# Grouped-query projection as three rounded products, with the head sums a tile ahead and the gates spread

**Profile.** The page is one execution under the profiler, slowest core; times in us unless marked ns, Lnnn a source line. Parts: engine busy times, 40 slices in busy tenths (PEclk is TensorE's granted clock), DMA queues, the critical chain, the costliest instruction groups (busy, mean ns, idle before and its releaser), DMA issues. The chain is left out here.

```text
span 2399.3 us, 36442 instructions
## 1 busy us (share of the span) xinstructions
PE 2247.4 (94%) x14536; PEld 1589.9 (66%) x14536; DVE 1291.8 (54%) x2418; ACT 942.4 (39%) x1939; POOL 307.1 (13%) x458
## 2 busy tenths in 40 slices
PE   6999999899999998989999999999999999889898
PEld 4656765685567776864866576657854777768657
DVE  3642764554656465583546247545645654855732
ACT  2422113553255265483224221135521652744721
POOL 0410001000100013022324000010011000220323
PEclk9999999999999999999999999999999999999999
DMA  7600100100020000113275001000001100002022
GB/s 241 243 36 29 57 18 1 55 2 15 13 67 2 4 5 7 37 37 133 79 254 224 29 1 57 19 32 24 2 15 38 42 2 6 4 7 72 2 88 88
DMA packets 75039, 124.93 MB, mean 52 GB/s; under 512 B 25778, under 2 KB 38962, under 8 KB 73332
## 3 DMA queue, kind: packets, MB, share of 16 engines
q1 hardware_dynamic: 73816, 121.64, 14.7%
q10 hardware_dynamic: 1056, 0.96, 0.2%
HBM read 105.38 MB, written 17.20 MB: 51 GB/s over the span
## 5 line engine op out<-in xcount | busy, mean ns | idle before, releaser
L666 PE MATMUL psum<-arena 128*32 128x128 f32 (+9 forms) x9392 | 1480.0, 388 | 57.4 <-issue 13.6
L666 PEld LDWEIGHTS psum<-arena 128*32 128x32 f32 (+3 forms) x9392 | 922.2, 150 | 540.3 <-issue 410.1
L670 PE MATMUL psum<-ident,arena 128*128 128x128 f32 (+1 forms) x2248 | 333.6, 278 | 67.3 <-ACT arena L1586 30.2
L1767 DVE TENSOR_TENSOR arena<-arena 128x32 f32<-128x32 f32 (+10 forms) x686 | 307.5, 494 | 111.2 <-ACT arena L1462 42.6
L670 PEld LDWEIGHTS psum<-ident,arena 128*128 128x128 f32 (+1 forms) x2248 | 252.2, 140 | 153.9 <-issue 103.4
L666 PE MATMUL psum<-k_parts,q_parts 96*128 96x384 f32 (+2 forms) x1000 | 268.9, 364 | 15.9 <-ACT arena L1497 4.7
L2061 DVE TENSOR_REDUCE st<-psum 128x1 f32<-128x1152 f32 (+1 forms) x144 | 177.9, 1237 | 55.2 <-PE psum L666 54.9
L2156 DVE TENSOR_REDUCE st<-psum 128x1 f32<-128x1152 f32 (+1 forms) x144 | 174.6, 1236 | 51.6 <-PE psum L666 51.3
L666 PEld LDWEIGHTS psum<-k_parts,q_parts 96*128 96x128 f32 (+1 forms) x1000 | 169.3, 192 | 34.2 <-issue 16.9
L1497 ACT ACTIVATE arena<-psum,st 128x1152 f32<-128x1152 f32 (+1 forms) x144 | 162.4, 1128 | 53.8 <-DVE st L2061 46.3
L1767 DVE TENSOR_TENSOR arena<-psum,arena 128x512 f32<-128x512 f32 (+2 forms) x104 | 57.2, 564 | 231.6 <-PE psum L666 231.6
(11 more groups left out here) (149 smaller groups left out, 1707.3 us busy)
## 6 DMA issues: line engine op xcount, KB each, us to landing
arena<-in_ada_w SPq DMA_DIRECT2D x12, 2048.0 KB, 8.7
arena<-in_w_in SPq DMA_DIRECT2D x10, 2048.0 KB, 8.3
arena<-in_x SPq DMA_DIRECT2D x18, 512.0 KB, 5.6
out_xs<-arena SPq DMA_DIRECT2D x18, 512.0 KB, 2.6
arena<-out_xs SPq DMA_DIRECT2D x18, 512.0 KB, 5.7
arena<-in_w_out SPq DMA_DIRECT2D x4, 2048.0 KB, 7.9
spectrum_kept<-arena SPq DMA_DIRECT2D x2, 2304.0 KB, 8.4
arena<-spectrum_kept SPq DMA_DIRECT2D x2, 2304.0 KB, 8.6
```

Of the source, the lines that this page charges most:

```text
L666: return nc.tensor.matmul(out, lhsT, rhs, start=start, stop=stop)
L670: return nc.tensor.transpose(out, src, ident[0:n, 0:n])
L1767: return nc.vector.tensor_tensor(out, a, b, op)
```

**Old kernel.**

| | us |
|---|---|
| median of 3 runs | 2402.87 (2402.76 to 2410.17) |
| the profiled execution's own time | 2401.12 |
| its span | 2399.3 |
| TensorE busy (matmuls) | 2247.4 (94%) |
| TensorE weight loads, beside the matmuls | 1589.9 (66%) |
| VectorE busy | 1291.8 (54%) |
| ScalarE busy | 942.4 (39%) |
| GpSimd busy | 307.1 (13%) |
| mean granted TensorE clock | 0.99 |

**Reference program.**

```python
def mixer(h, lp, layer_idx, ctx):
    b, n, _ = h.shape
    z = h @ lp['w_in']
    ...
    gq = rmsnorm(g_q.reshape(b, n, GQA_HEADS, GQA_HD), lp['gqa_q_norm'])        # 4 heads of 64
    gk = rmsnorm(g_k.reshape(b, n, GQA_KV_HEADS, GQA_HD), lp['gqa_k_norm'])     # 2 heads of 64
    gv = g_v.reshape(b, n, GQA_KV_HEADS, GQA_HD)
    ...
        gq = axial_rope(gq, row, col)
    ...
    o_gqa = gqa_blocks(gq.reshape(b, n, GQA_KV_HEADS, GQA_HEADS // GQA_KV_HEADS, GQA_HD), k_g, v_g).reshape(b, n, GROUP_W)
    ...
    o = jnp.concatenate([o_mla * jax.nn.silu(m_gate), o_gqa * jax.nn.silu(g_gate),
                         o_diff * jax.nn.silu(d_gate), o_hy * jax.nn.silu(hy_gate)], axis=-1)
    return o @ lp['w_out'], state
```

**Change tried.** The projection of tiles 2 to 8 is done from rounded parts: weights and tokens are each split into a rounded part (float32r, by ScalarE) and its rest (by VectorE), and three rounded products (high by high, high by low, low by high) take the place of one float32 product. The weights' high part is made at the end of the latent attention, their rest at the head of this stage; a token tile's rest is made three tiles ahead of the tile that VectorE norms. The sums of squares of tile i + 1 are taken ahead of the norming of tile i (`head_sums`, split off from `rstd`). Tile 2 is projected ahead of the tile loop, so that TensorE runs a tile further ahead, and three of the five gates move between the transposes of the last tiles.

```diff
--- before.py
+++ after.py
@@ -127,6 +127,11 @@
 ROPE_GQA = OT + 4 * TOK
 GAINS = ROPE_GQA + NT * 128
 ROPE_DIFF = (DQ + 128, SPLIT + 2 * 896)
+GQA_SPLIT = 2
+GQA_GATES = ((0, 0), (0, 1), (1, 0), (1, 1), (0, 2), (1, 2))
+GQA_W_HIGH = KB
+GQA_H_HIGH = (KB + 4096, TH["gqa"] + 1024)
+GQA_H_LOW = ((SPLIT + 2 * 896, SPLIT + 2 * 896 + 512), (TH["gqa"] + 2048, OT + 4 * TOK + 1792))
 CKEY_DIFF = SPLIT + 2 * 896 + NT * 128
 CKEY = {"gqa": GAINS + 384, "diff0": CKEY_DIFF, "diff1": CKEY_DIFF}
 ROT = CKEY_DIFF + 128
@@ -377,6 +382,11 @@
         w_low = pieces_of("w_low", [(W0 + part * 2048, WC) for part in range(4)], 4)
         o_high = pieces_of("o_high", [(HT + KD * WC + slot * D, P) for slot in range(3)], KD)
         o_low = pieces_of("o_low", [(SGH + TT * GW + slot * D, P) for slot in range(3)], KD)
+
+        gqa_w_high = pieces_of("gqa_w_high", [(GQA_W_HIGH + part * 2048, WC) for part in range(2)], 4)
+        gqa_w_low = pieces_of("gqa_w_low", [(W0 + part * 2048, WC) for part in range(2)], 4)
+        gqa_h_high = pieces_of("gqa_h_high", [(off, P) for off in GQA_H_HIGH], KD)
+        gqa_h_low = [pieces_of(f"gqa_h_low{slot}_", [(off, P) for off in offs], 4) for slot, offs in enumerate(GQA_H_LOW)]
 
         def at(off, *shape, parts=P, base=0):
 
@@ -829,6 +839,20 @@
                                   k == 0, k == KD - 1)
                     last.then_inc(*K.done(job))
 
+                def gqa_project(t, banks):
+
+                    for part in range(2):
+                        pe.wait_ge(*S.at("gqa_w_low", part))
+                    pe.wait_ge(*S.at("gqa_h_low", t))
+                    ps = claim(("proj", "gqa", t), banks)
+                    for k in range(KD):
+                        wh, wl = (w[k // 4][:, k % 4, :] for w in (gqa_w_high, gqa_w_low))
+                        hh, hl = gqa_h_high[t % 2][:, k, :], gqa_h_low[t % 2][k // 4][:, k % 4, :]
+                        mm(ps[:, :], hh, wh, k == 0, False)
+                        mm(ps[:, :], hh, wl, False, False)
+                        last = mm(ps[:, :], hl, wh, False, k == KD - 1)
+                    last.then_inc(*K.done(("proj", "gqa", t)))
+
                 def gate(grp, c, c0, f, i, banks):
 
                     weights(c)
@@ -1251,21 +1275,26 @@
                     vg = "gqa_gate" if grp == "gqa" else "diff_vg"
                     vg0, f = (0, 0) if grp == "gqa" else (GW, int(grp[4]))
                     gate(grp[:4], vg, vg0, f, 0, K.next())
+                    if grp == "gqa":
+                        gqa_project(GQA_SPLIT, K.next())
                     for i in range(1, TT + 1):
-                        if i == TT:
+                        if grp == "gqa" and i >= 7:
+                            gate("gqa", "gqa_gate", 0, *GQA_GATES[i - 6], K.next())
+                        elif i == TT:
                             gate(grp[:4], vg, vg0, f, 1, K.next())
                         parts_turned(grp, i - 1)
-                        t = i + AHEAD[grp] - 1
+                        t = i + GQA_SPLIT if grp == "gqa" else i + AHEAD[grp] - 1
                         if t < TT and grp == "gqa":
-                            project(grp, "proj", t, grp, 0, 512, K.next())
+                            gqa_project(t, K.next())
                         elif t < TT:
                             diff_project(grp, t, K.next())
                         elif t == TT and grp == "diff0":
                             prompt_values()
-                    gate(grp[:4], vg, vg0, f, 2, K.next())
                     if grp == "gqa":
-                        for i in range(3):
-                            gate("gqa", "gqa_gate", 0, 1, i, K.next())
+                        for f, i in GQA_GATES[4:]:
+                            gate("gqa", "gqa_gate", 0, f, i, K.next())
+                    else:
+                        gate(grp[:4], vg, vg0, f, 2, K.next())
                     parts_turned(grp, TT)
                     if grp != "diff1":
                         pe.wait_ge(*S.at(f"{grp[:4]}_values"))
@@ -1521,6 +1550,21 @@
                             exps(g)
                         if late(grp, g):
                             take(g - 2, 0)
+                        if grp == "mla" and len(units) + 1 <= g < len(units) + 3:
+                            gqa_round_weights(g - len(units) - 1)
+
+                def gqa_round_weights(part):
+
+                    act.wait_ge(*S.at(f"weights{SLOT['gqa', 0]}_loaded", ("gqa", 0)))
+                    act.wait_ge(*S.at("scores", ("mla", len(UNITS["mla"]) - 1)))
+                    nc.scalar.copy(gqa_w_high[part][:, :, :], W[:, SLOT["gqa", 0], 4 * part:4 * part + 4, :]
+                                   ).then_inc(*S.up("gqa_w_high", part))
+
+                def gqa_round_tokens(t):
+
+                    if t >= GQA_SPLIT + 2:
+                        act.wait_ge(*K.full(("proj", "gqa", t - 2)))
+                    nc.scalar.copy(gqa_h_high[t % 2][:, :, :], hT[:, :, t * P:(t + 1) * P]).then_inc(*S.up("gqa_h_high", t))
 
                 def out_square(t, half):
 
@@ -1706,7 +1750,9 @@
                             nc.scalar.copy(k_parts[0:96, :, kt * P:(kt + 1) * P],
                                            B(job, parts=96).rearrange("p (a n) -> p a n", a=4)).then_inc(*K.drained(job))
 
-                    order = six if grp == "gqa" else [(int(grp[4]), i) for i in range(3)]
+                    order = GQA_GATES if grp == "gqa" else [(int(grp[4]), i) for i in range(3)]
+                    if grp == "gqa":
+                        gqa_round_tokens(GQA_SPLIT)
                     for i in range(TT + 1):
                         if i < TT:
                             job, z = ("proj", grp, i), ZB + (i % 2) * WC
@@ -1719,13 +1765,17 @@
                             if grp == "gqa":
                                 ins = nc.scalar.copy(at(VV + key_tile(i) * GW, P), B(job)[:, 384:512])
                             ins.then_inc(*K.drained(job))
+                        if grp == "gqa" and i + GQA_SPLIT + 1 < TT:
+                            gqa_round_tokens(i + GQA_SPLIT + 1)
                         if i == 0:
                             gate_tanh(grp[:4], *order[0], order)
+                        if grp == "gqa" and i >= 7:
+                            gate_tanh("gqa", *order[i - 6], order)
                         if i >= 1:
                             parts_turned(i - 1)
                     if grp == "diff0":
                         keep_prompt_values()
-                    for f, i in order[1:]:
+                    for f, i in order[4 if grp == "gqa" else 1:]:
                         gate_tanh(grp[:4], f, i, order)
                     parts_turned(TT)
                     if grp == "diff0":
@@ -2286,12 +2336,36 @@
                         nc.vector.scalar_tensor_tensor(ql, q, scale, qh.bitcast(F32), ALU.mult, ALU.subtract)
                     tt(kd[:, :, 2, :], k, kd[:, :, 0, :].bitcast(F32), ALU.subtract).then_inc(*S.up("split", (grp, t)))
 
+                def head_sums(i):
+
+                    v.wait_ge(*K.emptied(("proj", "gqa", i)))
+                    z, r6 = ZB + (i % 2) * WC, st[:, 8 * (i % 2):8 * (i % 2) + 6]
+                    link(tt(at(SQ, 384), at(z, 384), at(z, 384), ALU.mult))
+                    link(nc.vector.tensor_reduce(r6, at(SQ, 6, 64), AX.X, ALU.add))
+                    nc.vector.tensor_scalar(r6, r6, 1.0 / 64, EPS, ALU.mult, ALU.add).then_inc(*S.up("variance", ("heads", i)))
+
+                def gqa_weights_rest(part):
+
+                    v.wait_ge(*S.at("gqa_w_high", part))
+                    v.wait_ge(*K.full(("proj", "gqa", GQA_SPLIT - 1)))
+                    tt(gqa_w_low[part][:, :, :], W[:, SLOT["gqa", 0], 4 * part:4 * part + 4, :],
+                       gqa_w_high[part][:, :, :].bitcast(F32), ALU.subtract).then_inc(*S.up("gqa_w_low", part))
+
+                def gqa_tokens_rest(t):
+
+                    v.wait_ge(*S.at("gqa_h_high", t))
+                    for part in range(2):
+                        ks = slice(4 * part, 4 * part + 4)
+                        last = tt(gqa_h_low[t % 2][part][:, :, :], hT[:, ks, t * P:(t + 1) * P],
+                                  gqa_h_high[t % 2][:, ks, :].bitcast(F32), ALU.subtract)
+                    last.then_inc(*S.up("gqa_h_low", t))
+
                 for grp, nh, n in (("gqa", 6, 64), ("diff0", 8, 32), ("diff1", 8, 32)):
                     if grp != "diff1":
                         v.wait_ge(*S.at(f"{grp[:4]}_params"))
                     if grp != "gqa":
                         v.wait_ge(*S.at("diff_rope", int(grp[4])))
-                    order = six if grp == "gqa" else [(int(grp[4]), i) for i in range(3)]
+                    order = GQA_GATES if grp == "gqa" else [(int(grp[4]), i) for i in range(3)]
                     og = OT + (2 if grp == "gqa" else 4) * TOK
                     if grp == "diff0":
 
@@ -2300,6 +2374,11 @@
```

(20 more changed lines are left out.)

**Estimate beforehand.** TensorE was taken to bound the front of the grouped-query stage before the change; per layer +8.2, +7.1, -7.03 and -1.7 us make about +6.7, two layers +13: 2416 us, range 2406 to 2426, slower 0.75.

**Outcome.** New time over old: 1.0062, so slower.

| | before | changed |
|---|---|---|
| median | 2403.67 us (6 runs) | 2419.27 us (6 runs, 2414.01 to 2424.51) |
| ratio to before | | 1.0062, 95% interval 1.0048 to 1.0075 |
| profiled execution, its own time | 2401.12 us | 2414.18 us |
| its span | 2399.3 us | 2412.4 us |
| first grouped-query stage, from its barrier to the first scores | 91.2 us | 97.7 us |

The changed kernel is 0.6% slower. The last two rows are read from the timelines: GpSimd's memset is the first work of the stage on that engine (586.07 and 586.11 us in the first layer, 1773.37 and 1777.73 in the second), and the first scores start at 677.22 and 683.76, then 1864.50 and 1875.79. The two stages are 6.5 and 6.9 us longer, 13.4 together, of 13.1 in the span.

The account below looks back on a forecast made before the run.

Parts of the forecast that it names:

- Step 1: Front of the grouped-query stage: TensorE sets the pace, a tile every 8.05 us; rounded products cut 7.03 us to 5.3.
- Step 2: Grouped-query tile loop: split, turned parts, copy, sums ahead, token rest and scaling run in series, 9.5 us a tile, 1.4 more.
- Step 3: Grouped-query stage: first split +8.2 us, five tiles +7.1, products -7.03 and -1.7; about +6.7 a layer, +13 for two.
- Five tiles: Tiles after the first split, each 1.4 us longer: +7.1 us a layer.
- one product fewer and one shorter one: End of a layer's tiles: one product fewer is left (-7.03 us) and the last is shorter (-1.7 us).
- The term for the first split: Stage's start: weights' rest 4.9 us, two token rests 2.4, sums ahead 1.4, ScalarE rounding 1.0, less root's 1.44: +8.2.
- Step 4: End of the grouped-query tiles: the spread gates hide what follows, leaving about +6.7 us a layer.
- The strongest other side: Tile loop: an early copy keeps sums from stalling; 7 us a tile, some 8 us gained a layer, 2387 us; faster 0.14.

**Why the prediction was right.**

**The cause.** The changed kernel is 0.6% slower (2419.27 us against 2403.67) because VectorE takes the head sums of tile i + 1 at the top of iteration i. They need a copy that goes into the buffer of tile i - 1, so it can't start before that tile's split, and ScalarE's program puts it behind the drains of that tile's transposes. Split, transposes, drains, copy, sums, token rest and norming became one chain of 9.24 us for a tile, where a tile of the kernel before took 7.87 us on average with TensorE busy all the time. TensorE's time for seven products shrank, and it waited up to 2.66 us a tile instead. Putting the sums back into their own iteration, and nothing else, turned the 0.6% loss into a 0.6% gain: 2394.76 us, ratio 0.9938 to the kernel before, with 7.34 us a tile.

**Step 1, TensorE sets the pace before and a tile's product shrinks by 1.7 us.** Right in its kind, and 0.3 us too large. In 56 us of the stage TensorE was busy for 55.44. Rounded products of the changed kernel start every 0.228 us, so 24 take 5.5 us from the first to where the next could start; where nothing waits, the transposes behind a float32 product start 6.87 us after it (650.37 and 657.24 us in the kernel before). The gain is 1.4 us a tile. The Trainium skill (FP8 and Floating Point Precision, TensorE Precision Notes) says that true FP32 takes four passes through the array, the high and low parts each with each; the three rounded products are those without low by low. By that page a tile's product would be three quarters of 7.03, an estimate of 5.3 us; the trace has 5.5.

**Step 2, the chain of 9.5 us a tile.** Right in its links, 0.26 us too long; 9.24 was measured. The difference to the kernel before still came out, as the 8.05 us that it was set against was too long too: 1.4 us were said, and 9.24 less the mean of 7.87 is 1.37. The terms: from the split's end to the copy 1.76 us (1.96 was said), from the copy to the end of the sums 2.0 (2.03), the token rest 1.2 to 1.3 (1.22), scaling to split 4.25 (4.28). Two kernels show which links are in it. With the copy ahead of the drains VectorE waited 0.84 us instead of 2.51 and the tile took 7.57 us; with the sums in their own iteration it waited for no copy. The Trainium skill (TensorE: Matmul & The Clock Gate, Architectural detail: the array is 16× 32×32, not 1× 128×128) calls the queues of ScalarE and VectorE strict first in, first out. The traces agree: the copy, whose projection and buffer were both ready at 610.62 us, started at 612.38, behind three drains.

**Step 3, the sum per layer.** Its total was right, and partly by luck. The first split was to come 8.2 us later and came 7.1 us later (593.97 and 601.11). Five tiles were to add 7.1 us and added 8.0: the sixth split started at 633.30 before and at 648.41 in the changed kernel. The two errors cancel: 15.3 us were said up to there and 15.1 measured. 6.9 of the 8.0 are the pitch (five times 9.24 less 7.87); the other 1.1 us came from TensorE's clock, which the sum did not hold. In the tile at 620 us the transposes took 1.97 us instead of 1.09, in the one at 639 us 1.43. From there one product fewer and one shorter one were to give 8.7 back; 8.6 came back, and the stage ended 6.5 us late in the first layer. In the second it was 6.9 us longer, 13.4 in all, where 13 were forecast; the medians are 15.6 us apart.

The term for the first split had the wrong make-up. It added the weights' rest, two token rests and the sums ahead one after the other, and priced the sums ahead at 1.4 us with no wait. Two kernels show otherwise. The first split stands 7.90 us into the stage before and 15.00 in the changed kernel. With float32 products and no rounding work at all it still stood at 13.77, and with all the rounding work but each tile's sums in its own iteration at 13.75. Either alone costs some 5.9 us, and both together 7.1, because they run side by side: the sums of tile 1 wait for its copy, which ScalarE makes behind the first gate's tanh, and that waits for the whole gate product (7.10 us). Without the rests VectorE stood for 6.13 us there; in the changed kernel the weights' rest (4.48 us) fills that time.

**Step 4, the spread gates hide what follows.** Right by the trace: with the gates behind the tiles again TensorE waited 1.47 and 3.09 us for the splits of tiles 6 and 7, and the two stages were 6.8 and 7.6 us longer than the changed kernel's. The whole time, 2432.23 us, has the ratio 1.0095 (1.0067 to 1.0122) against 1.0062 (1.0048 to 1.0075), which by itself is not clear of the noise.

**The strongest other side, a copy early enough, at 2387 us.** That is 16 us below the kernel before. The mechanism is real; by the stages the size was too large. It reckoned with 7 us a tile and with no wait for the copy. With the copy issued at once behind the split a tile took 7.57 us, as the reused buffer still costs 0.84 us of wait, and the two stages were 5.7 us shorter together than before (ratio 0.9966, about 8 us). Even with no wait for the copy, 0.61 us of wait for the root came back, the tile took 7.34 us, and the stages were 9.5 us shorter (ratio 0.9938, about 15 us).

**What the rounding is worth.** With the sums ahead as the change places them, rounded products are 0.9% slower than float32 ones (ratios 1.0062 and 0.9976; the stages are 97.7 and 90.7 us). The kernel with float32 products has the same loop, with the same wait of 2.51 us on VectorE, and its stage is no longer than before (90.7 and 91.2 us), because without the token rest the loop is 8.03 us a tile, close to TensorE's own 7.75, and because TensorE has tile 2's product to do while VectorE waits at the front. So neither part is slow alone: the loop comes to light when 1.29 us of token rest are added to it while 1.4 us are taken from TensorE's side. The fourth case, float32 products with the sums in their own iteration and the rest of the change kept, was not run; the kernel before, at 91.2 us a stage, is the nearest to it. So how much of the gain to 2394.76 us is the rounding's, and how much is that of tile 2 and the gates in their new places, is not shown.

**What to carry to other kernels.**

Before work is moved an iteration ahead, follow the buffer that it reads: with two buffers, the tile ahead overwrites the tile behind, so "ahead" means waiting for the tile behind to be finished, and every in-order queue between the two adds what stands in front of the copy. Compare that loop's length with the bound engine's time for a tile, and do it again when the bound engine gets faster: a loop of 8.03 us cost almost nothing beside TensorE's 7.75, and a loop of 9.24 cost up to 2.66 us of its waiting a tile once TensorE needed less and VectorE more. Look at the first round by itself too: there the sums ahead put 6.13 us of VectorE behind a copy that stood in ScalarE's queue behind a gate. Where a loop is closed, moving one copy ahead of three drains in ScalarE's program took back 1.67 us a tile.

**What the runs showed of the hardware.**

**The granted clock fell in a row of short waits.** The kernel before was granted 1.00 from 594 to 684 us, to the end of its first stage and past it. The changed kernel, whose TensorE was idle for up to 2.66 us in every 9.24, was granted 0.94 from 594 to 650 us, and this around the tile at 620 (stretch, its length, busy us of TensorE's matmuls and weight loads, VectorE, ScalarE and GpSimd, granted clock, DMA share, GB/s):

```profile
619.00:622.50 3.50, 2.58 (x10) 2.36 (x11) 0.83 (x4) 1.16 (x4) 0.00 (x0) 0.55 0.00 0
```

```profile
619.92 1.97 PE L680 MATMUL psum<-ident,split_buf 128*128 128x128 f32 x8 [2.65 <-DVE split_buf L1817]
...
621.54 0.78 PE L676 MATMUL psum<-gqa_w_high,gqa_h_high 128*128 128x512 f32 x1
...
639.22 1.43 PE L680 MATMUL psum<-ident,split_buf 128*128 128x128 f32 x8 [2.66 <-DVE split_buf L1817]
```

Of the two levels of 1.2 and 2.4 GHz it ran mostly at the lower there: the transposes took 1.97 us instead of 1.09, and that tile took 10.06 us instead of 9.24. The tile at 639 us, with transposes of 1.43 us, took 9.53, and in the second layer two of the first five tiles took 10.07 and 9.91. Not every wait did it: 2.66 us before the transposes at 610.68 left them at 1.09. In the two kernels whose waits were about 1 us (the sums in their own iteration, the copy ahead of the drains) the granted clock in the stretch was 1.00. No run changed the waits alone, so that they are the cause is argued from these kernels and not shown. The Trainium skill (TensorE: Matmul & The Clock Gate, HAM oscillation — how this bites in real kernels) tells of a matmul kernel whose waits between bursts throw the array back to the low clock at every tile; this trace agrees in kind only, with two tiles of five and 1.1 us lost.

**GpSimd's root takes longer while VectorE works.** It took 1.32 us a tile before, where VectorE waited for it, and 1.70 in the changed kernel, where it starts 0.18 us behind the first of VectorE's two token rest operations (1.29 us together). The first two lines stand for the tile at 614 us of the changed kernel. The token rest is only part of it: in the kernel with float32 products, where VectorE goes on with the norming and no token rest exists, the root took 1.56 us (the other two lines).

```profile
614.39 1.29 DVE L1817 TENSOR_TENSOR gqa_h_low<-arena,gqa_h_high 128x512 fp32r<-128x512 f32 x2
614.57 1.70 POOL L2454 TENSOR_TENSOR st<-st,mhalf 128x6 f32<-128x6 f32 x1 [7.54 <-DVE st L2345]
```

```profile
615.32 0.55 DVE L1811 TENSOR_TENSOR arena<-arena,st 128x384 f32<-128x384 f32 x1
615.49 1.56 POOL L2443 TENSOR_TENSOR st<-st,mhalf 128x6 f32<-128x6 f32 x1 [6.48 <-DVE st L2339]
```

The Trainium skill (SBUF — State Buffer, Summary: rules for kernel authors) says that of a VectorE operation with two SBUF inputs and a GpSimd operation that reads SBUF the second to issue is blocked until the first is done. The traces agree in the direction, with 0.38 and 0.24 us more; which part of the root was held is not shown. In the changed kernel it costs nothing, and with the sums in their own iteration it is part of the 0.61 us of wait for the root.

**The granted clock moves elsewhere too.** In the profile of the kernel before, the second layer's latent attention was granted 0.92 from 1622 to 1690 us, in that of the changed kernel 1.00. The changed kernel's second grouped-query stage began only 4.4 us after the other's, though its first stage had been 6.5 us longer. Whether the clock made this difference, and what lowered it, no experiment sought.
